# The head of an experts' loop: VectorE's order, two banks, earlier gathers and 60 identity products

## The diff under test

TensorE gets 60 identity products that start on a new semaphore, `nearly`, which VectorE raises behind the index search of the twelfth of 16 rounds, and that stand ahead of the wait for the choice's end. The first expert's two halves are turned into two banks. A product G waits for the first half of its rows, and at its fifth step for the second half. VectorE takes the gated product and the second expert's second half ahead of the split of slot 3. GpSimd issues six gathers, and each later gather ahead of the wait for an expert's result; a gather waits, as before, until its buffer has been turned.

```diff
@@ gpsimd
             start(pool, y_gone)
-            for e in range(EJ):
+            for e in range(EJ + 2):
                 gather(e)
             for e in range(LAST if keep_last or out is not None else NE):
+                if e + EJ + 2 < NE:
+                    gather(e + EJ + 2)
                 pool.wait_ge(y_in, 2 * (e + 1) + 2)
                 take_wait(NE + e)
                 pool.indirect_dma_start(m["x1"], bass.IndirectOffsetOnAxis(ap=rows[:, e:e + 1], axis=0), y[:, e % 2, :],
                                         None, compute_op=ALU.add).then_inc(added, 16)
-                if e + EJ < NE:
-                    gather(e + EJ)
@@ tensor
             ins.then_inc(aff_T, 1)
+            pe.wait_ge(nearly, 1)
+            keep_busy(pe, m, Y[:, 1, :], 60)
             pe.wait_ge(topped, 1)
...
             keep_busy(pe, m, Y[:, 1, :], 18)
             pe.wait_ge(sel_in, 1)
+            def turn_first(half):
+                bank = (TP, AP_)[half]
+                for k in range(4):
+                    kk = 4 * half + k
+                    ins = pe.transpose(bank[:, k, :], xs[:, 0, kk * P:(kk + 1) * P], ids[:])
+                ins.then_inc(xt_done, 1)
...
                 if what is G:
-                    pe.wait_ge(xt_in, i * (2 * EJ) + 2 * (j + 1) + 1)
                     pe.wait_ge(gu_free, i * EJ + (j + 1))
                 w = w_views(n, KD)
                 for k in range(KD):
+                    if what is G and k % 4 == 0:
+                        pe.wait_ge(xt_in, i * (2 * EJ) + 2 * j + k // 4 + 2)
...
+            pe.wait_ge(xs_in[0], 16)
             for half in range(2):
-                turn_x(0, 0, half)
+                turn_first(half)
@@ scalar
+            def take_first(half):
+                act.wait_ge(xt_done, half + 1)
+                act.activation(x_high[:, 0, 4 * half:4 * half + 4, :], (TP, AP_)[half][:, :, :], ACT.Copy).then_inc(xt_cast, 1)
...
-                take_x(0, 0, half)
+                take_first(half)
@@ vector
                 step(dve.max(vals[:, c8], work[:]))
                 step(dve.max_index(idx[:, c8], vals[:, c8], work[:]))
+                if r == CAP // 8 - 5:
+                    dve.nop().then_inc(nearly, 1)
...
+            def low_first(half):
+                of = slice(4 * half, 4 * half + 4)
+                dve.wait_ge(xt_cast, half + 1)
+                dve.tensor_tensor(x_low[:, 0, of, :], (TP, AP_)[half][:, :, :], x_high[:, 0, of, :].bitcast(F32), ALU.subtract)\
+                   .then_inc(xt_in, 1)
...
             for half in range(2):
-                low_x(0, 0, half)
+                low_first(half)
             low(0, 1)
             low(0, 2)
             low_x(0, 1, 0)
-            low(0, 3)
             gated(0, 0)
             low_x(0, 1, 1)
+            low(0, 3)
```

More of the change, by code:

```diff
@@ L4185, in moe_stage @@
         xs_in, add_up_in = [st.sem(f"xs_in{b}") for b in range(EJ)], st.sem("add_up_in")
+        nearly = st.sem("nearly")
         w_in, w_used = [st.sem(f"w_in{p_}") for p_ in range(DEEP)], st.sem("w_used")
```

## The computation

```python
def ec_moe(h, w_router, w_gate, w_up, w_down):
    b, s, d = h.shape
    cap = EC_FACTOR * s // N_EXPERTS          # 128 of 1024 tokens, 16 experts
    logits = jnp.einsum('bsd,de->bse', h, w_router).astype(jnp.float32)
    aff = jax.nn.softmax(logits, axis=-1)
    gates, idx = lax.top_k(aff.transpose(0, 2, 1), cap)
    xs = jax.vmap(lambda hb, ib: hb[ib])(h, idx)
    g = jnp.einsum('becd,edf->becf', xs, w_gate)
    u = jnp.einsum('becd,edf->becf', xs, w_up)
    y = jnp.einsum('becf,efd->becd', jax.nn.silu(g) * u, w_down)
    y = y * gates[..., None].astype(y.dtype)
    return jax.vmap(lambda ib, yb: jnp.zeros((s, d), yb.dtype).at[ib.reshape(-1)].add(yb.reshape(-1, d)))(idx, y)
```

## Where the time went without the edit

| what | value |
|---|---|
| median time | 3849.83 us |
| the profiled execution's own time | 3851.06 us |
| its span | 3849.3 us |
| TensorE busy | 3564.0 us (93%) |
| VectorE busy | 2520.6 us (65%) |
| ScalarE busy | 1853.2 us (48%) |
| DMA, mean | 158 GB/s |

### Profiler output for the unedited kernel

One profiled execution on the slowest core, in us unless ns is written; L12 is line 12 of the kernel. 1 busy time (PEld: TensorE's weight loads), 2 busy tenths in 40 slices (PEclk: granted clock), 3 DMA queues, 4 the chain that ended last, 5 costly groups with the idle time before them and its releaser, 6 DMA issues. The chain is left out here.

```text
span 3849.3 us, 57810 instructions
## 1 busy us (share of the span) xinstructions
PE 3564.0 (93%) x23078; PEld 2958.7 (77%) x23078; DVE 2520.6 (65%) x3931; ACT 1853.2 (48%) x2531; POOL 271.5 (7%) x178
## 2 busy tenths in 40 slices
PE   7999999989999999999999996799898999994996
PEld 4778888877777888887898775688786877774885
DVE  4477674488758677667333654788674766637886
ACT  4224432177334444434124753477535766533775
POOL 0000000100000000000000000244000000000542
PEclk9999999999999999999999998899998999997998
DMA  5011225531523337753323224699623031043997
GB/s 209 28 49 61 88 72 175 191 137 36 202 92 119 150 131 287 261 203 132 119 62 130 74 109 167 217 398 400 215 61 114 29 135 45 24 176 138 392 396 290
DMA packets 229433, 607.63 MB, mean 158 GB/s; under 512 B 30456, under 2 KB 130600, under 8 KB 211136
## 3 DMA queue, kind: packets, MB, share of 16 engines
q1 hardware_dynamic: 212896, 546.91, 38.1%
q0 software_dynamic: 13168, 55.16, 4.9%
q10 hardware_dynamic: 3120, 2.10, 0.2%
HBM read 483.38 MB, written 120.73 MB: 157 GB/s over the span
## 5 line engine op out<-in xcount | busy, mean ns | idle before, releaser
L4485 DVE TENSOR_TENSOR ring_r<-ring,oN_r 128x4096 fp32r<-128x4096 f32 x48 | 212.2, 4422 | 33.0 <-ACT oN_r L4390 33.0
L171 PE MATMUL scans_G<-ring_r 128*128 128x512 f32 x512 | 204.6, 400 | 0.0
L4259 POOL TENSOR_TENSOR moe_taker<-moe_zero 128x1 f32<-128x1 f32 x64 | 164.9, 2577 | 376.7 <-ACT moe_y L4471 346.8
L1433 DVE CUSTOM_DVE_ANT_0 oN<-heads_scores,heads_table 128x1024 f32<-128x1024 f32 x128 | 156.0, 1220 | 42.5 <-issue 42.5
L4390 ACT ACTIVATE oN_r<-ring 128x4096 fp32r<-128x4096 f32 x48 | 173.9, 3627 | 13.6 <-DMA ring<-in_w_all 12.3
L172 PE MATMUL scans_G<-hT_r,ring_r 128*128 128x512 f32 x448 | 175.1, 391 | 0.0
L173 PE MATMUL scans_G<-ring_r 128*128 128x512 f32 x448 | 175.0, 391 | 0.0
L1388 ACT ACTIVATE oN<-oN,heads_nm 128x1024 f32<-128x1024 f32 x128 | 146.7, 1146 | 23.4 <-DVE heads_nm L1433 20.2
L172 PE MATMUL mlp_ps<-mlp_room_r,ring_r 128*128 128x512 f32 x384 | 150.4, 392 | 0.0
L1351 PE MATMUL heads_turned<-identity,oN 128*128 128x128 f32 x1024 | 140.2, 280 | 2.7 <-ACT oN L1384 1.6
L1351 PEld LDWEIGHTS heads_turned<-identity,oN 128*128 128x128 f32 x1024 | 109.6, 140 | 37.5 <-issue 29.7
(11 more groups left out here) (811 smaller groups left out, 10811.3 us busy)
## 6 DMA issues: line engine op xcount, KB each, us to landing
ring<-in_w_all SPq DMA_DIRECT2D x78, 2048.0 KB, 15.2
moe_more<-in_w_all SPq DMA_DIRECT2D x16, 2048.0 KB, 15.6
hT<-in_w_all SPq DMA_DIRECT2D x16, 2048.0 KB, 16.3
hidden_operands<-mlp_room SPq DMA_DIRECT2D x56, 512.0 KB, 2.6
ring<-in_w_mlp SPq DMA_DIRECT2D x38, 512.0 KB, 5.7
ring<-in_w_mlp SPq DMA_DIRECT2D x8, 2048.0 KB, 8.1
ring<-in_w_all SPq DMA_DIRECT2D x12, 1024.0 KB, 6.2
branch_gates<-scans_stg SPq DMA_DIRECT2D x48, 256.0 KB, 2.0
```

Source lines behind the costliest of these rows:

```text
L171: pe.matmul(out, lh, rh, start=start, stop=False)
L1433: dve.tensor_tensor_reduce(out=sc[:, u % 3, :], in0=SA[:, 2 * (u % 2):2 * (u % 2) + 2, :].rearrange("p a n -> p (a n)"), in1=table[:], sca ...
L4259: pool.tensor_tensor(taker[:, n:n + 1], zero[:], zero[:], ALU.add)
L4485: dve.tensor_tensor(w_low[n % DEEP], w_raw[n % DEEP], w_high[n % HIGHS].bitcast(F32), ALU.subtract)\
```

## On the chip

About level: a run takes 0.35% more time than it did.

The changed kernel takes 3862.8 us (median of seven runs, 3859.69 to 3864.42) against 3849.69 us for the kernel before in the same runs: ratio 1.0035, interval 1.0025 to 1.0045. It is slower by about 13 us, where no change or a small gain had been forecast. The profiled execution has a span of 3861.3 us.

What follows compares the result with a forecast made beforehand. The prediction took TensorE to bound both expert stages, with the DMA engines full beside it in the loop. Its terms, +6.0 - 2.1 - 4.3 - 2.4 = -2.8 us a stage, twice -5.6, taken as -4, gave 3846 us, between 3836 and 3857.

Steps and rivals of the forecast that it cites:

- TensorE sets the pace of the loop: Loop of both expert stages: TensorE busy 199.37 of 200 us, so the change acts only in each stage's head.
- the term for GpSimd's order: GpSimd's early gathers: should bring almost nothing, since TensorE hardly waits for them; no term in the sum.
- The 60 identity products hold TensorE when the choice of tokens is ready: Head of each stage: 120 records need about 16.1 us where 10.2 are there, so the selection's transposes come 6.0 us late.
- The two banks, VectorE's order and the clock: Head of each stage: savings of 2.1 us (first turn), 4.3 (second expert's product) and about 2.4 (half-speed clock).
- the clock's 2.4: Second expert's product: the half-speed clock of its first 5 us should go without the pause, about 2.4 us a stage.
- It ends slower if the weight loads hold the loop: Loop: weight loads start about 4 us later, twice 4 us gives 3858 us; chance 0.12 for slower by over 0.2%.
- The sum: Both stages: +6.0 - 2.1 - 4.3 - 2.4 = -2.8 us per stage, twice -5.6 us, taken as -4.

## Looking back

### Why the prediction was wrong

The main cause of the slower time is the place of GpSimd's later gathers, ahead of the add of an expert's rows. With two lines moved, so that each gather is issued behind the add, the changed kernel went from 3862.8 us (ratio 1.0035 to the kernel before) to 3842.86 us (0.9978): 22 us less by the ratios, and below the kernel before. With four gathers ahead and GpSimd's whole order as before it took 3842.22 us (0.9977). So at a depth of six the order is it, and not the two gathers more.

- *TensorE sets the pace of the loop, so the change can only act in the head; early gathers should bring almost nothing, since TensorE hardly waits for them.* This step failed: the change acted in the loop, and the term for GpSimd's order, put at nothing in the sum, was the largest cost (22 us). The step asked only what an earlier gather is worth to the engine that reads the rows, and not what it displaces on the engine that issues it. GpSimd's loop is serial: add, wait until it has landed, release one of two buffers. In the old order the gather's issue lay inside that wait; of 17.7 us from add to add 12.7 were the landing, and about 2.4 were to spare. In the new order the issue lies outside, the add's data come behind the gather's, and add follows add after 19.8 us on the mean of nine turns, where TensorE needs one each 17.7. The two buffers hide this for some experts; then ScalarE waits for a buffer (21.0 us in five waits), its casts and VectorE's splits come late, and TensorE waits for those: it is busy for 194.13 us of 200 instead of 199.37. Between 2620 and 2680 us it is 5.6 us idle of 60, and the granted clock falls to 0.91 in the last third.
- *The 60 identity products hold TensorE when the choice of tokens is ready, and make it late by 6.0 us a stage.* The mechanism was right: TensorE turned the choice 5.3 us after VectorE had it. In the time they cost 16 us with GpSimd's order as before (ratio 0.9977 with the 60 products, 0.9936 without) and 14 us with the new order, against twice 6.0 forecast; both differences have intervals that reach down to 12 us or less. A part that the forecast did not have, 1.6 us a stage, is in the last section.
- *The two banks, VectorE's order and the clock bring 2.1 + 4.3 + 2.4 = 8.8 us a stage.* Right, and a little short: with these alone the first stage, from the choice's end to the loop's last eviction of rows, goes from 299.8 to 289.3 us (10.5 us), and the kernel takes 3828.26 us, ratio 0.9936. Of the 10.5 us, 8.0 lie ahead of the second expert's product, where 2.1 + 4.3 had been forecast, and 2.6 behind it, where the clock's 2.4 had. No run parts the banks from VectorE's order. Alone this part would have been a clear gain of 0.64%.
- *It ends slower if the weight loads hold the loop.* That rival, at 3858 us and so above the forecast's own upper bound of 3857, gave the right direction and the wrong mechanism; that it came near the measured time is luck. With the 60 products left out and the old order on GpSimd the head is at its shortest, TensorE is busy for 199.45 us of 200 in the loop, and the time, 3828.26 us, is the lowest of all.
- *The sum.* In ratios: -0.0064 for the head, +0.0041 for the 60 products, +0.0058 for the order on GpSimd, 1.0035 in all. The forecast had the sum of the first two nearly right, at 3846 us, and the third at nothing; 3842 us is what the kernel takes without the third.

What stays open: in the profiled executions of the changed kernel and of the same with GpSimd's order put back, the order costs 8.1 and 9.0 us in the two stages, each from the choice's end to the loop's last eviction of rows (303.6 - 295.5, 304.5 - 295.5): 17.1 of a difference of 20.7 us in the spans (3861.3 - 3840.6). The other 3.6 us lie outside the two stages, in code that is the same in both kernels; no run ties them to an instruction. No run has four gathers ahead with the later ones ahead of the add, so what the order would cost at that depth is not shown.

### What to carry to other kernels

On an engine that issues transfers in order and waits for one of them to land, put what isn't urgent behind the urgent one, so that its issue fills the wait; ahead of it, it lengthens a serial chain as it did here, although the engine that reads the rows hardly waited for them. Compare that chain's length per turn with the pace of the bottleneck engine before and after, and count the buffers that hide a difference. A filler has to end before the work it fills for is ready: multiply its count by the time of one at the clock it will have.

### What the hardware showed that was not expected

A filler that is made ready can undo the next one. With the 60 products ahead of it, the second filler of 18 products ran at full clock and ended early. TensorE's timeline with GpSimd's order put back and the 60 products kept:

```profile
2427.65 4.29 PE L180 MATMUL moe_y_ps<-identity 128*128 128x128 f32 x36
2434.68 0.63 PE L4331 MATMUL moe_xt_ps<-identity,moe_xs 128*128 128x128 f32 x4 [2.74 <-DMA moe_xs<-h_rows,moe_rows]
...
2436.81 0.63 PE L171 MATMUL moe_g_ps<-oN_r,moe_x_high 128*128 128x512 f32 x1 [1.07 <-DVE moe_x_low L4561]
```

With the 60 products left out as well:

```profile
2421.35 6.60 PE L180 MATMUL moe_y_ps<-identity 128*128 128x128 f32 x36
2428.51 0.63 PE L4328 MATMUL moe_xt_ps<-identity,moe_xs 128*128 128x128 f32 x4 [0.56 <-DMA moe_xs<-h_rows,moe_rows]
...
2430.64 0.47 PE L171 MATMUL moe_g_ps<-oN_r,moe_x_high 128*128 128x512 f32 x1 [1.07 <-DVE moe_x_low L4556]
```

And the stretches at the first product, first with the 60 products, then without them (the last three columns are granted clock, DMA share and GB/s):

```profile
2436.80:2440.00 3.20, 3.19 (x8) 2.52 (x9) 3.20 (x2) 0.00 (x0) 0.00 (x0) 0.53 0.60 221
```

```profile
2430.60:2434.00 3.40, 3.36 (x15) 2.80 (x16) 3.40 (x2) 0.00 (x0) 0.00 (x0) 1.00 0.58 207
```

The same 36 records take 4.29 us instead of 6.60. The gather is no sooner there: the first rows are turned 7.0 and 7.2 us after the filler's start. So the pause grows from 0.56 to 2.74 us. The first product then starts at the lower clock level of 1.2 GHz (0.53 in its first 3.2 us) instead of at 2.4 GHz (1.00); in the changed kernel the granted clock is 0.62 from 2438 to 2442 us, about its first product's start. From the first product to the second expert's it is 14.75 us (2451.56 - 2436.81) with the 60 products and 13.19 us (2443.83 - 2430.64) without: 1.6 us a stage that they cost beside the delay. The Trainium skill, in "TensorE: Matmul & The Clock Gate", section "What's actually happening", has the engine's clock set by how busy it has been lately; the trace agrees, with 0.53 behind the longer pause and 1.00 behind the shorter one.

The add's landing depends on what was issued ahead of it: a median of 12.7 and at most 14.1 us before the change, 13.1 and at most 17.7 us after it, where the gather comes first. How far ahead matters. For the add at 2618.31 us in the changed kernel the gather is issued 1.4 us ahead (at 2616.93 us), and the wait for the add ends at 2635.83 us, 17.5 us after its issue. One turn earlier the gather is 5.6 us ahead, and the wait ends after 12.6 us (2616.30 - 2603.66):

```profile
2598.11 0.99 POOL L4270 DMA_INDIRECT moe_xs<-h_rows,moe_rows  x1
2599.12 4.38 POOL L4260 TENSOR_TENSOR moe_taker<-moe_zero 128x1 f32<-128x1 f32 x1
2603.66 1.59 POOL L4281 DMA_INDIRECT x_rows<-moe_y,moe_rows  x1 [0.16 <-issue]
2616.30 0.19 POOL L4260 TENSOR_TENSOR moe_taker<-moe_zero 128x1 f32<-128x1 f32 x1 [11.05 <-DMA x_rows<-moe_y,moe_rows]
```

That turn pays on GpSimd instead. The small operation in front of the add takes 4.38 us where VectorE starts a split of 4.43 us just ahead of it (at 2599.03 us) and ends with it; it takes 0.20 us at 2617.94 us, where VectorE runs none. The Trainium skill, in "DMA: Bandwidth & Descriptors", section "Two DMAs through the same engine are not ordered", says that within one queue of a DMA engine descriptors start in order. The longer landings agree with that; no run here measured it apart from the weight loads that share the engines.
